# MLP up-projection by seven half-size products (Strassen) in quarters 1 to 3, with the loops unrolled

### What is the reference?

```python
D_FF = 4 * D_MODEL                      # 4096

def hybrid_layer(x, positions, norm_mix, w_in, conv_w, w_conv_out, ret_norm, w_ret_out, w_o,
                 norm_mlp, w_up, w_down):
    ...
    h2 = rmsnorm(x, norm_mlp)
    return x + jnp.square(jax.nn.relu(h2 @ w_up)) @ w_down
```

### Which lines change?

The up steps of quarters 1 to 3 are marked `seven`; those of quarter 0 stay as they were, with a `mix` step after each. A seven step treats its 1024x512 weight block as 2x2 quarters of 512x256, and its tokens as two halves of 256. Seven products are made, each of one 128x1024 operand chunk (24 matmuls of 256 columns, three for each weight tile as before: hi x hi, lo x hi, hi x lo). Their operands B11, T1, T2, B21, T3, B22, T4 are quarters of the weights or sums of them, which VectorE forms in place in the raw slots. The activations are quarters of h or the four mixed tiles that the `mix` steps make once in a layer. ScalarE copies partial sums between banks or into SBUF ("seeds"), and TensorE accumulates on. The quarters of the other layers' products are as before. `Loop` is gone: each repetition is written out.

```diff
+B11, T1, T2, B21, T3, B22, T4 = range(7)
-    rest = [Loop("half", 2, [s("cc", 4, 1), s("cu", 4, 1), s("cb", 4, 1), s("ga", 4, 1)]),
-            s("merge", 4, 1, j=0), s("merge", 4, 1, j=1), *last_product(4, "m", "mlp"),
-            Bind("quarter", 0, [*up(True), *down()]), Loop("quarter", QUARTERS - 2, [*up(), *down()], 1)]
+    def up():
+        return [s("up", 0, 1, j=0, seven=True), s("up", 0, 1, j=1, seven=True)]
+    def first_up():
+        return [s("up", 4, 1, True, j=0), s("mix", part=0), s("up", 4, 1, j=1, led=True), s("mix", part=1)]
...
+    for step, after in zip(working, working[1:]):
+        if step.args.get("seven"):
+            after.args["led"] = True
...
         def _(pe):
+            def seven_products(step):
+                set_ = begin_turn()
+                first, lent, sum_, last = (bank[set_ + n] for n in range(4))
...
+                plan = ((first, of_quarter(0, early_t), True, 0, None), (lent, of_mixed(0), True, 0, 0),
+                        (sum_, of_mixed(1), False, 1, 1), (first, of_quarter(1, early_t), False, 1, None),
+                        (sum_, of_mixed(2), False, 3, 2), (last, of_mixed(3), False, 3, 3),
+                        (sum_, of_quarter(1, late_t), False, 4, None))
+                for place, (to, tile, fresh, seeds, mix) in enumerate(plan):
+                    pe.wait_ge(lo_ready, T.value("chunk", place + 1))
...
+                    if seeds:
+                        pe.wait_ge(seeded, T.value("seeds", seeds))
+                    for k in range(DT // 2):
+                        for n in range(2):
+                            w = slice(k * SEQ // 2 + n * P, k * SEQ // 2 + n * P + P)
+                            out = to[:, n * SEQ // 2:(n + 1) * SEQ // 2]
...
+                    if place < len(plan) - 1:
+                        mm.then_inc(chunk_used, 1)
+                    else:
+                        mm.then_inc(bank_ready, 4)
...
         def _(act):
             def split_ahead(step):
...
+                if step.args.get("seven") and step.args.get("led"):
+                    seeds(0)
                 for n, slot in [next_slot(T)] if runs_ahead(step) else split_slots(T, step):
...
+                    round_ahead(n, slot)
+                    if step.args.get("seven"):
+                        seeds(n - RING + 1)
+            def seeds(used):
+                set_ = 4 * (T.fixed["turn"] % 2)
+                first, lent, sum_, last = (bank[set_ + n][:, :] for n in range(4))
+                for at, out, src in ((1, sum_, first), (2, kept(T, 0), lent), (3, last, sum_), (5, kept(T, 1), sum_)):
+                    if at == used + 1:
+                        act.wait_ge(chunk_used, T.value("used", at))
+                        A.activation(out, src, ACT.Copy).then_inc(seeded, 1)
...
             def up(step):
+                if step.args.get("seven"):
+                    n = AHEAD + step.chunks
+                    act.wait_ge(bank_ready, T.value("turn", 4, 4))
+                    round_ahead(n, (T.fixed["chunk"] + n) % RING)
+                    split_vec(lambda n: up_t[:, n, :], lambda n: 4 * step.args["j"] + n, lambda n: n + 1 + (n >= 2))
+                    return
...
         def _(dve):
+            def remainder(n, slot):
...
+                if place == T1:
+                    loaded(2)
+                    dve.wait_ge(combined, 4 * group + 1)
+                    V.tensor_tensor(raw[1], raw[2], raw[1], ALU.subtract).then_inc(combined, 1)
...
+                if place == B11:
+                    loaded(1)
+                    dve.wait_ge(lo_ready, T.value("chunk", n + 1))
+                    V.tensor_tensor(raw[0], raw[1], raw[0], ALU.subtract).then_inc(combined, 1)
+                elif place == T1:
+                    dve.wait_ge(lo_ready, T.value("chunk", n + 1))
+                    V.tensor_tensor(raw[0], raw[0], raw[2], ALU.subtract).then_inc(combined, 1)
+                elif place == B21:
+                    dve.wait_ge(lo_ready, T.value("chunk", n))
+                    V.tensor_tensor(raw[0], raw[0], raw[3], ALU.add).then_inc(combined, 1)
...
+            def up_of_seven(step):
...
+                banks(3)
+                V.tensor_tensor(pair(0, early_t), first, scale(early_t), ALU.mult).then_inc(evacuated, 1)
+                V.tensor_tensor(pair(0, late_t), sum_, scale(late_t), ALU.mult).then_inc(evacuated, 1)
+                V.tensor_tensor(pair(2, early_t), last, kept_lent, ALU.add).then_inc(evacuated, 1)
+                V.tensor_tensor(pair(2, late_t), kept_sum, kept_lent, ALU.add).then_inc(evacuated, 1)
+                n = AHEAD + step.chunks
+                remainder(n, (T.fixed["chunk"] + n) % RING)
...
+                for n in range(2):
+                    read(1)
+                    squared_relu(n)
+                read(3)
+                V.tensor_tensor(up_t[:, 2:4, :], up_t[:, 2:4, :], rms[:, :].unsqueeze(1).to_broadcast([P, 2, SEQ]),
+                                ALU.mult).then_inc(vec, 1)
+                got(3)
+                for n in range(2, 4):
+                    squared_relu(n)
+                split_lo(lambda n: up_t[:, n, :], lambda n: 4 * step.args["j"] + n)
```

More of the change, by code:

```diff
@@ L95 @@
 PARTS = 3
+B11, T1, T2, B21, T3, B22, T4 = range(7)
+SEVEN = (B11, T1, T2, B21, T3, B22, T4)
+MIX_AT = 4 * SEQ
 A_TAIL = 11276
@@ L198, in s @@
             incs["vec"] = incs.get("vec", 0) + 1 + DT
+        if args.get("seven"):
+            chunks = len(SEVEN)
+            incs = {**incs, "vec": 5, "seeds": 4}
+        if kind == "mix":
+            incs = {**incs, **({"a_lo": 3} if args["part"] else {"a_lo": 1, "act_out": DT // 2})}
         return Step(kind, chunks, turns, incs, stats=stats, **args)
@@ L264, in retention, with rest @@
                 Bind("half", 0, [s("ret_proj", 4, 1, **args)]), Bind("half", 1, [s("ret_proj", 4, 1)])]
-    rest = [Loop("half", 2, [s("cc", 4, 1), s("cu", 4, 1), s("cb", 4, 1), s("ga", 4, 1)]),
-            s("merge", 4, 1, j=0), s("merge", 4, 1, j=1), *last_product(4, "m", "mlp"),
-            Bind("quarter", 0, [*up(True), *down()]), Loop("quarter", QUARTERS - 2, [*up(), *down()], 1)]
+    def rest():
+        return [*(Bind("half", n, [s("cc", 4, 1), s("cu", 4, 1), s("cb", 4, 1), s("ga", 4, 1)]) for n in range(2)),
+                s("merge", 4, 1, j=0), s("merge", 4, 1, j=1), *last_product(4, "m", "mlp"),
+                Bind("quarter", 0, [*first_up(), *down()]),
+                *(Bind("quarter", n, [*up(), *down()]) for n in range(1, QUARTERS - 1))]
@@ L281, with flat @@
-COUNTED = ("turn", "chunk", "used", "a_hi", "a_lo", "act_out", "vec", "stats", "sumsq_read", "halves")
+    items = lru + fox + [first, last, s("final")]
+    working = [step for step, _ in flat(items) if step.chunks]
+    for step, after in zip(working, working[1:]):
+        if step.args.get("seven"):
+            after.args["led"] = True
+    return items
+def flat(items, env=None):
+    for item in items:
+        if isinstance(item, Bind):
+            yield from flat(item.body, {**(env or {}), item.name: item.value})
+        else:
+            yield item, {**(env or {}), **item.args}
@@ new lines, with __init__, load @@
+class Chunks:
+    def __init__(self, items):
+        self.operand, self.groups, raw = [], 0, 0
+        self.raw_slot, self.raw_loads, self.raw_free = [], [], []
+        free, loads = [0] * RING, [0] * RING
+        def load():
+            slot = free.index(min(free))
+            self.raw_free.append(free[slot])
+            self.raw_slot.append(slot)
+            loads[slot] += 1
+            self.raw_loads.append(loads[slot])
+            free[slot] = math.inf
+            return slot
+        steps = [(step.chunks, bool(step.args.get("seven"))) for step, _ in flat(items)]
+        for chunks, seven in steps + [(AHEAD, False)]:
+            if not seven:
+                for _ in range(chunks):
+                    self.operand.append((None, len(self.raw_slot), None))
+                    free[load()] = len(self.operand)
+                continue
+            first, done = len(self.raw_slot), len(self.operand)
+            slots = [load() for _ in range(4)]
+            for slot, last in zip(slots, (T4, T3, B22, T3)):
+                free[slot] = done + last + 1
+            self.operand += [(place, first, self.groups) for place in SEVEN]
+            self.groups += 1
+        self.n_raw = len(self.raw_slot)
@@ L284, in step_delta @@
+COUNTED = ("turn", "chunk", "used", "a_hi", "a_lo", "act_out", "vec", "stats", "sumsq_read", "halves", "seeds")
 def step_delta(step):
@@ L299, in delta @@
             total[k] += v
-    return {k: v * item.count for k, v in total.items()}
+    return total
 class Tally:
@@ L314, in value, with walk @@
     def value(self, name, plus=0, times=1):
[L315 to L319, removed]
+        return times * self.fixed[name] + plus
     def var(self, name):
-        return next(v for n, v, _ in reversed(self.loops) if n == name)
```

(167 more changed lines are left out.)

27 lines of the change are left out of this document (12 added, 15 removed).

### What did one profiled run look like?

How to read it: one execution, slowest core, us unless ns; L and a number is a source line. 1 busy time by engine, 2 the same in 40 slices (tenths; PEclk the granted TensorE clock), 3 DMA queues, 4 the chain that set the end, 5 groups by cost and what they waited for, 6 DMA issues and landing times.

```text
span 2154.8 us, 27916 instructions
## 1 busy us (share of the span) xinstructions
PE 2131.7 (99%) x10212; PEld 1850.7 (86%) x10222; DVE 1291.5 (60%) x1848; ACT 837.9 (39%) x1174; POOL 1.4 (0%) x6
## 2 busy tenths in 40 slices
PE   9999999999999999999999999999999999999998
PEld 8878878878888888888888888888888888888887
DVE  8888785768665645656454455765435655553545
ACT  6776464645443313224222223443312234222222
POOL 0000000000000000000000000000000000000000
PEclk9999999999999999999999999999999999999999
DMA  5323212222232233232333323222333233333332
GB/s 181 116 100 108 88 60 79 79 84 98 79 101 86 98 101 104 97 108 88 108 103 103 103 93 108 89 79 90 106 99 106 87 110 106 98 98 107 99 106 79
DMA packets 59512, 211.68 MB, mean 98 GB/s; under 512 B 6736, under 2 KB 7120, under 8 KB 59280
## 3 DMA queue, kind: packets, MB, share of 16 engines
q1 hardware_dynamic: 59040, 208.83, 29.6%
q0 software_dynamic: 224, 1.31, 0.2%
q10 hardware_dynamic: 144, 0.12, 0.0%
HBM read 208.14 MB, written 2.10 MB: 98 GB/s over the span
## 4 chain that ended last, share of the span: by engine, by line
PE 83%; DVE 3%; ACT 1%; issue 1%; DVEq 0%; ACTq 0%
PE bank L690 24%; PE bank L691 24%; PE bank L692 24%; PE bank L685 2%; PE bank L686 2%; PE bank L687 2%; PE bank L870 1%; PE bank L862 1%; ACT arena L1255 0%; PE bank L940 0%; PE bank L938 0%; PE bank L939 0%; DVE w_lo L1423 0%; PE bank L843 0%; PE bank L950 0%
## 5 line engine op out<-in xcount | busy, mean ns | idle before, releaser
L1423 DVE TENSOR_TENSOR w_lo<-w_raw,w_hi 128x1024 fp32r<-128x1024 f32 x387 | 463.8, 1214 | 681.2 <-ACT w_hi L1030 680.1
L1030 ACT ACTIVATE w_hi<-w_raw 128x1024 fp32r<-128x1024 f32 x387 | 400.0, 1046 | 836.6 <-PE bank L692 805.9
L690 PE MATMUL bank<-h_hi,w_hi 128*128 128x512 f32 x1788 | 681.3, 381 | 2.3 <-DVE arena L1462 1.1
L691 PE MATMUL bank<-h_lo,w_hi 128*128 128x512 f32 x1788 | 677.7, 379 | 0.0
L692 PE MATMUL bank<-h_hi,w_lo 128*128 128x512 f32 x1788 | 677.7, 379 | 0.0
L690 PE MATMUL bank<-y_hi,w_hi 128*128 128x512 f32 x1048 | 398.9, 381 | 5.4 <-DVE y_lo L1467 3.4
L691 PE MATMUL bank<-y_lo,w_hi 128*128 128x512 f32 x1048 | 397.7, 380 | 0.0
L692 PE MATMUL bank<-y_hi,w_lo 128*128 128x512 f32 x1048 | 397.7, 379 | 0.0
L690 PEld LDWEIGHTS bank<-h_hi,w_hi 128*128 128x128 f32 x1788 | 337.9, 189 | 53.3 <-issue 3.9
L691 PEld LDWEIGHTS bank<-h_lo,w_hi 128*128 128x128 f32 x1788 | 338.0, 189 | 48.7 <-issue 1.4
L692 PEld LDWEIGHTS bank<-h_hi,w_lo 128*128 128x128 f32 x1788 | 337.9, 189 | 48.0
(11 more groups left out here) (241 smaller groups left out, 1518.6 us busy)
## 6 DMA issues: line engine op xcount, KB each, us to landing
w_raw<-in_stream SPq DMA_DIRECT2D x389, 512.0 KB, 3.3
x<-in_x_t SPq DMA_DIRECT2D x8, 256.0 KB, 6.6
out_t<-x SPq DMA_DIRECT2D x8, 256.0 KB, 2.2
arena<-in_consts POOLq DMA_DIRECT2D x1, 1024.0 KB, 5.5
w_raw<-in_stream SPq DMA_DIRECT2D x2, 256.0 KB, 4.2
arena<-in_positions POOLq DMA_DIRECT2D x1, 256.0 KB, 6.1
vec_t<-in_vecs ACTq DMA_DIRECT2D x1, 112.5 KB, 3.1
ident<-in_consts SPq DMA_DIRECT2D x1, 64.0 KB, 6.5
```

Source lines behind the costliest of these rows:

```text
L690: pe.matmul(out, w_hi[:, slot, w], streamed(a_h), start=first, stop=False)
L691: pe.matmul(out, w_hi[:, slot, w], streamed(a_l), start=False, stop=False)
L1030: A.activation(w_hi[:, slot, w], w_raw[:, slot, w], ACT.Copy).then_inc(hi_ready, 1)
L1423: V.tensor_tensor(w_lo[:, slot, w], w_raw[:, slot, w], w_hi[:, slot, w].bitcast(F32), ALU.subtract).then_inc(lo_ready, 1)
```

### How fast was the old version?

| | |
|---|---|
| median of 3 runs | 2156.46 us |
| profiled execution | span of 2154.8 us in the trace; the three timed executions took 2156.46, 2157.38 and 2156.32 us |
| TensorE matmuls | busy 2131.7 us (99%), 10212 |
| TensorE weight loads | busy 1850.7 us (86%), 10222 |
| VectorE | busy 1291.5 us (60%), 1848 |
| ScalarE | busy 837.9 us (39%), 1174 |
| mean granted TensorE clock | 0.997 |
| DMA | 211.68 MB, mean 98 GB/s |

### Did it help?

New time over old: 1.0146, so slower.

The changed kernel takes 2188.22 us (median of 4 runs, 2187.33 to 2190.09) against 2156.92 us before: a ratio of 1.0146, 95% interval 1.0131 to 1.016, or 31.3 us more. The prediction was 2171 us, so it had the direction and less than half of the size. The profiled execution took 2187.33 us, with a span of 2185.5 us (before: 2154.8).

What follows compares the result with a forecast made beforehand. The prediction took TensorE as the limit where the change acts, with VectorE and ScalarE waiting for it. It summed 2156.5 + 14 (pairs) + 0.5 (mixed activations) = 2171 us, range 2158 to 2186.

Steps and rivals of the forecast that it cites:

- A 256-column matmul every 0.112 us, 12 steps giving 23 us: Changed up steps on TensorE: each goes from 20.7 to 18.8 us; twelve give 23 us if nothing waits.
- A seed copy queued behind the y_hi and these behind VectorE: Second step of a pair, ScalarE's queue: the first seed copy comes late, so TensorE stands still about 6.2 us.
- A pair takes 37.5 + 6.2 = 43.7 us: Pair of seven-product steps: products plus standstill, against 41.4 us before; 2.3 us more, times six pairs, 14 us.
- Quarter 0: Mixed activations made where VectorE has room, the last just preceding the fourth down chunk: 0 to 1 us more in all.
- Unrolled loops have nothing to give back: Loop ends: the loops had no gap there, so unrolling them was to gain nothing.
- The other side: VectorE's tail shorter or earlier, wait under 3.9 us a pair: 2145 us at 2 us; chance of over 0.2% faster 0.10.

### Why the prediction had the direction right and the size wrong

The main cause: in the second step of each pair of seven-product steps ScalarE reaches the first seed copy (the bank-to-bank copy that the third product adds to) only behind the four y_hi of the first step, and these wait for VectorE. TensorE stands still for 6.15 us, six times (36.9 us), and after each wait its granted clock is 0.50 for 3 to 6 us, which costs another 13.9 us. Against these 51 us stands the gain of the shorter products, 23 us. Both halves were shown on the chip: with the waits filled by idle matmuls the kernel took 2174.4 us instead of 2188.2, and with the same work in an order that leaves no wait in the pairs it took 2136.3 us, 20.7 us faster than the kernel before.

Point by point:

- *A 256-column matmul every 0.112 us, 12 steps giving 23 us.* Right. With no waits left in the pairs the kernel gains 20.7 us; 12 x 1.96 = 23.5, less 2.4 for quarter 0 (below), is 21.1. The Trainium skill, "TensorE: Matmul & The Clock Gate" (Back-to-back issue gap), gives columns/2.4 + 2.5 ns for the isolated gap between two matmuls at full clock, and about 131 ns for 512 columns in a stream of weight loads and matmuls. The stream here, a weight load before each matmul, does not agree with the second figure: it took 215.8 ns at 512 columns (5.18 us for 24 in the kernel before), and the measurement decides. It agrees with the first, an estimate of 215.8 ns; for 256 columns that estimate is 109.2 ns, a little under the 111.7 ns measured (1.34 us for 12).
- *A seed copy queued behind the y_hi and these behind VectorE: 6.2 us of standstill in a pair, ended 30.3 us after its start.* Right: 6.15 us, and the copy ended 30.3 us after the start (1168.20 to 1198.48). With that one copy moved ahead of the y_hi the wait was 3.2 us and the kernel took 2168.1 us. What was left came from the fifth product's remainder behind the y_lo, which the prediction had not needed to see.
- *A pair takes 37.5 + 6.2 = 43.7 us: six times 2.3 us, 14 us.* This is the step that failed. It priced a standstill at its own length and let TensorE go on at full clock. After the 6.15 us the matmuls came every 0.213 us at a granted clock of 0.50, and not every 0.112 us. The term left out is 13.9 us (2188.2 us, against 2174.4 with the same waits filled by idle matmuls), as large as the whole predicted loss; 14 + 13.9 leaves 3.4 us to the measured 31.3, of which quarter 0 takes 2.4.
- *The clock's price could have been read before.* The trace of the kernel before has one wait of this kind, 3.4 us long, far from the change (timeline, then a window of it and one ahead of it):

```profile
162.38 0.77 PE L690 MATMUL bank<-y_hi,w_hi 128*128 128x512 f32 x1 [3.40 <-DVE y_lo L1467]
162.94 0.63 PE L691 MATMUL bank<-y_lo,w_hi 128*128 128x512 f32 x1
163.36 0.63 PE L692 MATMUL bank<-y_hi,w_lo 128*128 128x512 f32 x1
...
165.74 0.38 PE L692 MATMUL bank<-y_hi,w_lo 128*128 128x512 f32 x1
165.95 0.38 PE L690 MATMUL bank<-y_hi,w_hi 128*128 128x512 f32 x1
```

```profile
155.00:158.90 3.90, 3.90 (x19) 3.14 (x17) 3.90 (x6) 3.18 (x5) 0.00 (x0) 1.00 0.23 62
162.30:165.00 2.70, 2.62 (x6) 2.19 (x7) 1.74 (x3) 2.67 (x5) 0.00 (x0) 0.50 0.53 194
```

  Behind it 512-column matmuls start every 0.43 us instead of 0.216 for about 3 us, at a granted clock of 0.50: some 1.5 us lost on top of the 3.4. Six such terms would have made 9 us and the sum 2180 us, inside the range but 8 us short of the time. One reading is not enough: the kernel with only its loops unrolled, which ran later, has the same wait of 3.40 us, and there the clock was 0.50 for 5.9 us behind it (the same kind of window):

```profile
162.10:168.00 5.90, 5.89 (x14) 4.72 (x15) 3.07 (x5) 5.38 (x8) 0.00 (x0) 0.50 0.32 92
```

  That is 3 us lost, and six times 3 us would have made 2189 us. By these two readings the estimate is 2180 to 2189 us. The mean clock of 0.997 hides it, so it has to be looked for behind the longest wait. The Trainium skill, "TensorE: Matmul & The Clock Gate" (The HAM clock gate), states that idleness drops the clock to half until the engine has been busy again for a while; the six waits of the changed kernel agree, 0.50 after each.
- *Quarter 0: 0 to 1 us.* It was 2.4 us, two waits of 1.2 us, and not where they were looked for (the fourth down chunk was in time). The list of waits has y_lo on the 512-column products go from 3.4 us in one wait to 5.8 us in three, and the kernel with its loops unrolled but neither seven products nor mix steps has 3.4 in one again. The cause, by the code: the first down step counts its y_lo back from the latest total of the `a_lo` semaphore. The mix steps add four counts to it, so the second y tile waits for the first y_lo of the second up step, which is needed only three tiles of 12 matmuls, 7.8 us, later. The trace agrees: TensorE stops after the first 12 matmuls of the down step and goes on at 1041.82 us, and VectorE starts these y_lo (0.68 us each) at 1041.09. That this count is the cause was not tried apart.
- *Unrolled loops have nothing to give back.* Right: unrolled, with the up steps as before, the kernel took 2156.9 us against 2157.0.
- *The other side: a wait under 3.9 us in a pair would make the kernel faster.* Too simple for the same reason as the sum. At 3.2 us the kernel still took 2168.1 us, 0.6% slower than before: the clock fell after three of the six waits in the shortest of its four runs (2163.8 us), and the longer ones had lower mean clocks, down to 0.989 at 2172.3 us. The 2.4 us of quarter 0 came on top. Only the order without a wait in the pairs was faster.

In the account of the two spans (2154.8 us before, 2185.5 after), 36.9 + 2.4 + about 13.6 (27 us at half clock) - 23.5 makes 29.4 us of the 30.7; the other 1.3 us were not traced to a place.

### What carries over to other kernels?

A gain in an engine that is never idle is lost easily. When matmul work gets shorter, follow every new dependent copy through the queue of the engine that makes it: what stands ahead of it there, and what that waits for, decides, and not the engine's share of busy time. Price a standstill of TensorE at its length plus what the clock takes afterwards (here 6.15 us + 2.3 us), and mend it by order first: here three copies and three chunks moved up in the queues turned 1.5% slower into 0.9% faster, with no work taken away.

### What did the runs show of the hardware that was not expected?

- After a standstill of 6.15 us the granted clock was 0.50 in six cases of six, for 3 to 6 us. After 3.2 us (first seed copy moved ahead of the y_hi) it was lowered in three cases of six in the shortest of four runs (means of 0.50 to 0.70 over the next 5.4 to 5.6 us). After the one wait of 3.4 us near 162 us, which all six kernels have, it was 0.50 in each of the six traces. After 1.2 us it stayed at 1.00 (window from 1041.8 us of the changed kernel, clock 1.00). With the six waits of 3.2 us the run times spread over 8.6 us, the longer ones at the lower mean clock (0.994 to 0.989), against 1.6 us without waits in the pairs (four runs each).
- 27 matmuls thrown away in each wait made the kernel 13.9 us faster than standing still: 5.8 us of useless work in each cost nothing, since TensorE had to wait anyway, and the clock stayed at 1.00.
- With three seed copies and three chunks moved up, VectorE at 19.96 us busy of 20 did not slow TensorE at all (171 matmuls, clock 1.00): what it makes stood in the right order.
